# Hybrid decoder block on eight cores: the input's two loads issued ahead of the conditioning vector, the columns and the identity

### What is the reference?

```python
mod = silu(c) @ w_ada + b_ada
shift1, scale1, gate1, shift2, scale2, gate2 = split(mod, 6)
h = rms_norm(x, norm1_g) * (1 + scale1) + shift1
proj = h @ w_in            # latents, keys, values, gates, recurrence inputs
...                        # sparse attention, HGRN2 recurrence, merge
x = x + gate1 * (merged @ w_out)
h2 = rms_norm(x, norm2_g) * (1 + scale2) + shift2
x = x + gate2 * (square(relu(h2 @ w_mlp1 + b_mlp1)) @ w_mlp2 + b_mlp2)
```

### What does the change do?

The two loads of `xT` move from behind the small loads to ahead of them. The weight units that follow keep their place in the queue, and no other engine's program changes.

```diff
@@ -250,11 +250,11 @@
         @block.sync
         def _(sp):
             xv = xt.rearrange("(j k p) t -> j p k t", p=P, k=KC // 2)
+            for j in range(2):
+                sp.dma_start(xT[:, 4 * j:4 * j + 4], xv[j]).then_inc(x_loaded[j], 16)
             sp.dma_start(c_row[:], c).then_inc(c_loaded, 16)
             sp.dma_start(col[:], cols).then_inc(col_loaded, 16)
             sp.dma_start(con[:, 0:P], consts[:, 0:P]).then_inc(ident_loaded, 16)
-            for j in range(2):
-                sp.dma_start(xT[:, 4 * j:4 * j + 4], xv[j]).then_inc(x_loaded[j], 16)
             for s, (kind, n) in enumerate(ORDER):
                 if s == 4:
                     sp.dma_start(con[:, P:N_CONST], consts[:, P:N_CONST]).then_inc(con_loaded, 16)
```

### What does the profiler show before the change?

How to read it: one execution, slowest core, us unless ns; L and a number is a source line. 1 busy time by engine, 2 the same in 40 slices (tenths; PEclk the granted TensorE clock), 3 DMA queues, 4 the chain that set the end, 5 groups by cost and what they waited for, 6 DMA issues and landing times.

```text
span 317.0 us, 3431 instructions; the slowest of 8 cores (312.9 to 317.0 us)
## 1 busy us (share of the span) xinstructions
PE 253.4 (80%) x1374; PEld 153.3 (48%) x1374; DVE 180.0 (57%) x295; ACT 78.7 (25%) x138; POOL 70.2 (22%) x38
## 2 busy tenths in 40 slices
PE   4027795989999999999908998999659898967754
PEld 1025574768878778888207654444233232213210
DVE  2389999911859999999999267960130101101012
ACT  3541132147454545004300102920210000002000
POOL 1038868873825373000000000000000000000000
PEclk9999989799999999799966999999958999999998
DMA  5999989699749394999999999999999999999981
GB/s 106 359 286 329 296 309 351 231 315 336 263 119 271 141 264 141 276 303 347 331 340 347 338 351 340 348 337 340 301 351 337 347 346 328 359 339 344 346 277 44
DMA packets 14898, 93.80 MB, mean 296 GB/s; under 512 B 1697, under 2 KB 2081, under 8 KB 4386
## 3 DMA queue, kind: packets, MB, share of 16 engines
q1 hardware_dynamic: 14882, 93.58, 89.6%
HBM read 93.31 MB, written 0.26 MB: 295 GB/s over the span
## 4 chain that ended last, share of the span: by engine, by line
DVE 42%; PE 28%; DMA 23%; issue 2%; ACT 2%; SPq 1%; POOL 0%; DVEq 0%
PE bank L678 27%; DMA ring<-in_units 23%; DVE ring L475 19%; DVE score L565 4%; DVE top L564 3%; DVE sc L511 3%; DVE kd L553 2%; DVE xT L507 2%; DVE xT L513 1%; DVE decay L551 1%; DVE kd L547 1%; DVE kT L577 1%; DVE fT L546 1%; PE bank L916 1%; ACT L426 0%
## 5 line engine op out<-in xcount | busy, mean ns | idle before, releaser
L475 DVE CUSTOM_DVE_ANT_0 ring<-ring,c_act,col 128x1024 f32<-128x1024 f32 x48 | 74.5, 1599 | 0.2
L678 PE MATMUL bank<-h_hi,w_hi 128*128 128x512 f32 x72 | 31.2, 434 | 12.3 <-POOL h_lo L287 12.3
L292 POOL TENSOR_TENSOR w_lo<-ring,w_hi 128x1024 fp32r<-128x1024 f32 x12 | 32.6, 2717 | 27.6 <-ACT w_hi L323 27.6
L655 DVE TENSOR_TENSOR u_in<-bank,col 128x512 f32<-128x512 f32 x4 | 2.8, 692 | 60.9 <-PE bank L958 60.9
L678 PE MATMUL bank<-ring,h 128*64 128x512 f32 x128 | 31.1, 637 | 7.1 <-DMA ring<-in_units 3.9
L678 PE MATMUL bank<-ring,uT 128*64 128x512 f32 x128 | 29.4, 599 | 8.7 <-DVE uT L657 4.5
L678 PE MATMUL bank<-h_lo,w_hi 128*128 128x512 f32 x72 | 29.9, 415 | 0.0
L678 PE MATMUL bank<-h_hi,w_lo 128*128 128x512 f32 x72 | 29.9, 415 | 0.0
L678 PE MATMUL bank<-ring,h_own 128*64 128x512 f32 (+2 forms) x160 | 26.7, 455 | 0.0
L678 PE MATMUL bank<-w_hi,h_hi 128*128 128x512 f32 x64 | 26.5, 414 | 0.0
L678 PE MATMUL bank<-w_lo,h_hi 128*128 128x512 f32 x64 | 25.7, 401 | 0.0
(11 more groups left out here) (209 smaller groups left out, 351.6 us busy)
## 6 DMA issues: line engine op xcount, KB each, us to landing
ring<-in_units SPq DMA_DIRECT2D x82, 1024.0 KB, 20.0
ring<-in_units SPq DMA_DIRECT2D x8, 450.0 KB, 11.8
xT<-in_xt SPq DMA_DIRECT2D x2, 1024.0 KB, 9.8
ring<-in_units SPq DMA_DIRECT2D x1, 768.0 KB, 8.5
con<-in_const SPq DMA_DIRECT2D x1, 610.0 KB, 18.8
out<-y SPq DMA_DIRECT2D x2, 128.0 KB, 1.7
con<-in_const SPq DMA_DIRECT2D x1, 64.0 KB, 3.5
col<-in_cols SPq DMA_DIRECT2D x1, 60.5 KB, 1.8
```

Of the source, the lines that this page charges most:

```text
L292: g.tensor_tensor(w_lo[:, n % SPLITS], ring[s][:, 1024 * (j % 2):1024 * (j % 2) + 1024], w_hi[:, n % SPLITS].bitcast(F32), ALU.subtract).t ...
L475: v.tensor_tensor_reduce(out=w, in0=w, in1=c_act[:], scale=1.0, scalar=col[:, V_BADA + f:V_BADA + f + 1], op0=ALU.mult, op1=ALU.add, accum ...
L678: return nc.tensor.matmul(out_, lhsT, rhs, start=start, stop=stop, skip_group_check=True)
```

### How long did it take before?

| what | us |
|---|---|
| median of 3 runs | 322.2 (321.65 to 322.45) |
| the profiled execution, its own time | 318.78 |
| its span on the slowest core | 317.0 |
| spans of the eight cores | 312.9 to 317.0 |
| PE busy | 253.4 (80%) |
| DVE busy | 180.0 (57%) |
| ACT busy | 78.7 (25%) |
| DMA queue q1 | 93.58 MB, 89.6% of 16 engines |

### Faster or slower?

The kernel now needs 1.1% more time.

| | before | changed |
|---|---|---|
| median, us | 322.06 (321.65 to 322.45) | 325.74 (325.29 to 326.09) |
| ratio | | 1.0113, 95% interval 1.0095 to 1.0132 |
| profiled execution, own time / span | 318.78 / 317.0 | 325.88 / 324.1 |

Four executions of each stand behind the medians, 3.7 us apart. The two profiled executions lie 7.1 us apart: the one of before was 3.3 us faster than its median. So the size of the change is read from the medians, and the profiles are used stage by stage.

The account below looks back on a forecast made before the run. The start was taken as bounded by a chain of in-order work on ScalarE and VectorE, not by bytes. The last square at 21.1 us instead of 15.8, 5.3 us later, nearly all passed on, gave 327.2 us, range 324.8 to 329.0.

Parts of the forecast that it names:

- The early input gains nothing: Start of the kernel: input issued about 1.26 us earlier, alone landing near 12.3 us, a gain of 1.3 us at most.
- In which order transfers land: Load queue: if it works in order, the vector behind 2 MB lands with the end of the input, near 12.3 us.
- The delay at the last square, 5.3 us: ScalarE's squares behind the sigmoids: the last ends at 12.3 + 4.39 + 4.38 = 21.1 us instead of 15.8.
- The columns and the identity "are wanted no sooner": Small loads behind the input: they land just behind the vector and are wanted no sooner; no size given.
- Nearly all of it reaches the end: After the start: weights wait for ring slots freed by VectorE and TensorE, so nearly all of the 5.3 us remains.
- The other side, an overtaking vector that lands before 7 us: Load queue: one-packet vector overtakes the input on a free DMA engine; time about 321.2 us; chance of faster 0.08.

### Why was the prediction right, with one term too large and one step wrong?

**The main cause.** The conditioning vector, 4 KB, now queues behind 2 MB of input and lands at 11.18 us instead of 2.37 (mean of eight cores). On ScalarE the eight squares of the input stand in program order behind the vector's two sigmoids, so they end at 19.71 us instead of 15.31, although half of their data is there at 8.2 us and all of it at 11.75 us. This was shown from both sides. With the vector alone moved behind the input and everything else as before, the kernel took 330.85 us against 325.77 beside it, and its first scaling of the input came 5.7 us later. With vector and columns put back in front and the rest of the change kept, it took 323.56 us against 324.85 for the kernel before and 328.14 for the change on the same chip. And with the loads left in the changed order, but the squares and their additions taken ahead of the vector's work on ScalarE and VectorE, the first scaling came at 20.95 us against 20.55 before and 24.96 and 24.39 in two executions of the change; the cores that kept a granted clock of 0.94 or more then took 315.2 us in the mean, against 314.9 for the kernel before. So nearly all of what the late transfer costs comes through the order of instructions, and the early start of the input itself costs nothing that these runs can see.

**The early input gains nothing: right, by a bound that the prediction did not name.** Issued 1.26 us sooner, it was to land 1.3 us sooner, and did: its second half landed at 11.75 us instead of 13.10. But the prediction took the start to be set by the input's landing alone, and that reading was incomplete. The chain that ended last in the kernel before has, just ahead of the last addition at 16.10 us, the landing of the first weight unit (start us, us, what):

```profile
3.03 13.02 DMA ring<-in_units
```

VectorE multiplies this unit before the first scaling. It landed at 16.26 us in the mean, and VectorE came to it at 16.69; with the unit landing there, an earlier input could gain no more than these 0.4 us. With vector and columns in front and the input issued 0.46 us sooner, the additions did end 0.7 and 0.9 us earlier in two runs, VectorE then waited for the first unit, and 0.2 to 0.3 us remained at the first scaling.

**In which order transfers land: right in effect, mis-sized.** The prediction put the vector's landing with the end of the input, near 12.3 us. It landed at 10.04 to 12.21 us, 11.18 in the mean, and the columns behind it at 12.45. On four of the eight cores it was there clearly before the input's second half, by 0.9 to 1.7 us. Core 6 has the largest distance; the loads of the input, the longer of their times to landing, and the vector's first reader:

```profile
L254 SPq DMA_DIRECT2D xT<-in_xt x2: 427/462/497, 0.7 to 1.2; - x2
DMA to landing us min/median/max: 7.8/9.1/10.5
...
10.04 3.75 PE L678 MATMUL bank<-c_row,ones 1*128 1x512 f32 x4 [10.04 <-DMA c_row<-in_c]
```

The second half landed there at 1.2 + 10.5 = 11.7 us. The Trainium skill, "DMA: Bandwidth & Descriptors", section "Why a DMA increments its semaphore by 16 and not by 1", says that a transfer runs on up to 16 engines and is done when the slowest is, while one of few engines waits for those alone. The trace agrees with a vector on one engine: it has the vector as a single packet of 4096 bytes, and 99 transfers with 16 packets of 4 bytes each, less 15, and the 128 rows of the columns of 484 bytes make 99 x 16 - 15 + 128 = 1697, the number of packets under 512 B in the profile. That the vector overtakes for this reason is argued, not shown; no run changed on how many engines it goes.

**The delay at the last square, 5.3 us: 4.4.** This is the term that was too large. The forecast added the vector's landing (12.3 us), broadcast and sigmoids, and all eight squares, and took off the old end of the last square. It was made on the slowest core, whose input landed 0.5 us and whose last square ended 0.5 us later than the mean of the cores; the two cancel. In the mean the vector came 0.6 us ahead of the end of the input (11.18 against 11.75), and broadcast, sigmoids and squares took 8.53 instead of 8.77 us. 5.3 - 0.6 - 0.2 = 4.5, and 4.4 was measured.

**The columns and the identity "are wanted no sooner": wrong for the columns.** VectorE's very first instruction reads the columns. With the vector back in front and the columns still behind the input, VectorE stood idle to about 12.1 us and the first scaling came 1.0 us later than in the kernel before. In the changed kernel itself this is hidden behind the vector, whose sigmoids and squares end later still (19.71 us). For the identity the step was right: moved behind the input by itself it cost nothing.

**Nearly all of it reaches the end: right.** The delay was 4.41 us at the first scaling, 4.22 at the residual sum (`x + gate1 * ...`, near 227 us), and 3.7 in the medians (1.13%, interval 0.95 to 1.32%, that is 3.1 to 4.3 us). Up to about 62 us VectorE works almost without a pause (busy for 40.7 of the 42 us from 20 us on, in the kernel before), later the chain goes over TensorE and back, and the slots into which the weights are loaded are freed that much later: the DMA queue waited 73.0 to 75.7 us for VectorE on the eight cores instead of 68.3 to 71.1. With the vector alone moved and a delay of 5.7 us at the start, 5.6 us stood at the residual, so the same holds for a second size of delay.

**The other side, an overtaking vector that lands before 7 us: did not happen.** It did overtake part of the input, but on no core and in no run did it land before 8.8 us when it stood behind the input.

The time was forecast as 327.2 us and was 325.74, inside the range; of the 1.5 us between them 0.9 are the delay at the start, sized too large, and the other 0.6 lie within the interval of the measurement.

### What carries over to other kernels?

Order the first loads by who waits for them in program order, not by size or by which is on the longest computation: a transfer of 4 KB that took 1.6 us in front took 9.4 us from its issue behind 2 MB, and everything behind its first reader waited too. Before a load is moved back, look at the first instruction of every engine that reads it and at what stands behind that one. If a small load has to be late, turning the engines' own order undoes most of the harm, but count the table loads of ScalarE, 1.28 us each, that the new order adds. And before a load is moved forward, look at what else its reader waits for: here the first weight unit left 0.4 us to gain.

### What did the runs show of the hardware that was not expected?

- The vector behind 2 MB landed at 11.18 us in the mean, before the columns, 12.45 us, though these were issued only 0.4 us later; between cores of one execution its landing varied by 2.2 us (10.04 to 12.21).
- Two executions of the changed kernel moved weights at 338 and at 345 GB/s (mean of the eight cores, 240 to 300 us) with all DMA engines full. Their last weight unit landed at 316.0 and at 312.7 us, almost as far apart as the change moved the median.
- A table load of ScalarE waited for the data of the instruction behind it (8.75 us), when the squares stood first. With the sigmoids first it ran at 0.73 us, ahead of their data.
